# A hybrid streaming encoder step on one core: whole-row cache loads, keys in a weight slot, and x1 through the dense product

## The chip, the core and the metric

The kernel runs on one core of a Trainium2 chip. Its engines are TensorE (PE, matmuls, with a separate weight load PEld), VectorE (DVE), ScalarE (ACT), GpSimd (POOL) and SyncE (SP), which here only issues transfers. Sixteen DMA engines serve the core's queues. The metric is the device time of one execution in microseconds (us).

## The reference

One layer of a streaming encoder is computed for two groups of tokens: 256 frames of a new stream (the prompt) and 8 running streams of 16 frames each (the sample, with 128 cached rows per stream). The width is 1024, the type float32.

```python
h = RMSNorm(x); proj = h @ w_in                  # q, k, v of branches A and B, an indexer, 2 x 1024 gates
oA = attention over the top-k keys that the indexer picks      # 8 heads of 64, rotary
oB = attention over the chunk's band, with a learned bias      # 8 heads of 64
x = x + w_out(sigmoid(gA) * (oA @ w_br_a) + sigmoid(gB) * (oB @ w_br_b))     # called x1 below
h = RMSNorm(x)                                   # PEER: 16384 experts of one neuron, 8 heads
s1, s2 = (h @ w_pq) against two tables of 128 keys             # per head; top 16 of each
e, g = top 16 of the 16 x 16 sums, and their softmax           # per head: 128 experts for a token
a = gelu(dot(u[e], h))
x = x + sum over e of (g * a) * v[e]
```

The sample's attention reads its cached keys and values: `cache_a_k`, `cache_a_v`, `cache_b_k`, `cache_b_v`, each 8 streams x 128 rows x 512 floats (8 heads of 64), 2 MB.

## The kernel before

**Lanes and tiles.** Tokens are worked in three tiles of 128: the prompt's first and second (lanes A and B) and the sample (lane C). Each lane goes through the projection, the two branches, gates, `w_out`, the norm and the queries (the product with `w_pq`, loaded as four pieces pq0 to pq3 of 512 columns, 2 MB each), and DVE then picks the experts (the routing).

**The experts.** For every tile, 128 rows of `peer_u` per token are gathered: POOL issues one gather of 128 x 4 KB for each of a token's 128 experts (L711) into a ring of 6 buffers, and DVE multiplies the row with h and sums it (L1748). That is rows 0 to 383, 128 for each tile. For the sample, rows 384 to 511 gather from `peer_v`, and DVE adds each, scaled, to x1 (L1753). For the two prompt tiles the sum over v is a dense product instead: weights g * a are spread into a matrix of 16384 experts x 128 tokens per tile. That dense build takes 32 groups of 4 tokens per tile: ACT and DVE write one-hot rows (L997, L1004, L1735), PE multiplies them (L1347), ACT copies the result into place (L972). Two PSUM banks take turns, so a group's matmuls wait for the copy of the group two before. When both matrices stand, PE multiplies them with all of `peer_v`: 128 blocks x 4 matmuls into four banks called `wide`, one for each tile and half of the width (L1362). SP streams the blocks through four buffers (L602).

**The order.** Each engine runs a row loop or a step loop, and between its turns it advances generators, one for each piece of work. The piece says in a table at which position its next step may come: `FIRST_AT`, `SECOND_AT`, `SAMPLE_AT` by lane, `QUERY` for the query products, `ROUTE` for the routing, `DENSE` for the dense builds. On DVE and POOL a position is worth four gathered rows; on PE and ACT the tables only order the work. So the tables set each engine's instruction stream by hand, and semaphores do the rest. DVE's part of lane C's branch b is: copy a head pair's queries apart for the 8 streams (L1415), one pair ahead of the position of that pair's scores, and only when PE has scored the pair two before:

```python
yield at["score_" + ab][hp] - 1
v.wait_ge(to(C, "pair_scored"), m - 1)
```

PE's part of a score pair is: transpose the cached keys of that pair (L1034, ACT copies them at L744), then the score matmuls (L1155, L1162). The values' products follow after the softmax (L1200, L1206). The query products are L1310, the router's scores against the key tables L1319.

**Weights and caches.** In the stretch of interest two weight slots of 2 MB take turns (`ring` and a part of `arena` in the rows). The table `LOADS` lists every weight load with its slot; SP issues a load when the slot's previous tenant has had its last use (`last_use`), and stands still until then, so all later transfers of its queue stand too. The caches come in pieces of one head pair: 16 transfers of 512 KB (`cache_load`, L527), each row of a piece 128 floats, 512 bytes. Keys and values have two buffers each (`raw`, `vc`), and a piece waits for the transposes or the products of the piece two before. These pieces stand between the weight loads in SP's order.

**The end.** PE's last matmuls of each bank signal `sums_done`. DVE, when its last row is added (`row_used` 512), signals the sample's store and then adds the four banks of `wide` to x1 (L1764); SP stores y_sample (L605) and then the four quarters of y_prompt (L610).

Of the kernel before, what the change touches and what calls it, by code (L numbers as in the profile page):

```python
# [11 lines left out]
ALU = mybir.AluOpType  # L12
# [3 lines left out]
P = 128  # L16
# [3 lines left out]
SAMPLE = 2  # L20
# [57 lines left out]
class Lane:  # L78


    def __init__(self, name, group, t, hT, qT, kT, keys, values, ikT, iqT, oT, merged, merge_tmp, mergedT, gates, h2T,
# [27 lines left out]
                 values_a=[27.5, 28, 28.5, 29.5], heads_b=26.5, score_b=[29.5, 31, 32.5, 33.5], soft_b=36.5,  # L109
                 values_b=[39, 39.5, 40.5, 41], gates=[34, 35, 38, 41], gate_copy=[37.5, 37.5, 38.5, 41.5],  # L110
# [5 lines left out]
QUERY = dict(first=[-8, -4, -3, -2], second=[25, 27, 29, 31], sample=[55.5, 57.5, 59, 61])  # L116
# [36 lines left out]
def build(nc, i, o):  # L153

    with ExitStack() as ctx:
# [82 lines left out]
        raw = part(0, 2048).rearrange("p (s b c) -> p s b c", s=2, b=STREAMS)  # L238
        kT = [chunks(part(2048 + 1024 * n, 1024), PAIRS) for n in range(2)]
        kcT = part(2048, 2048).rearrange("p (s b c) -> p s b c", s=2, b=STREAMS)  # L240
# [4 lines left out]
        vc = part(4096, 2048).rearrange("p (s b c) -> p s b c", s=2, b=STREAMS)  # L245
# [131 lines left out]
        LOADS += [(owner, name, (n + 1) % 2) for owner in ("second", "sample") for n, name in enumerate(REST)]  # L377
# [4 lines left out]
        def last_use(n):  # L382

            owner, name, _ = LOADS[n]
            if name in NAMES7:
                return f"{owner}_group_done", (NAMES7.index(name) + 1) * (2 if owner == "late" else 1)
# [6 lines left out]
        def weights_dram(name):  # L393
            for group_name, c0, c in GROUPS:
                if name == group_name:
                    return i["w_in"][:, c0:c0 + c].rearrange("(k p) c -> p k c", p=P)
# [61 lines left out]
        def _(sp):  # L458
# [54 lines left out]
            def cache_load(what, n):  # L513

                br, hp = divmod(n, PAIRS)
                src = i[f"cache_{'ab'[br]}_{what}"][0].rearrange("b k h d -> k b (h d)")[:, :, hp * P:hp * P + P]
                if n >= 2:

                    b2, hp2 = divmod(n - 2, PAIRS)
                    if what == "k":  # L520
                        sp.wait_ge(to(C, "transposed"), batch(C, "cache", b2, hp2, 1) + 1)
                    elif n < 6:
                        sp.wait_ge(to(C, "pv_done"), b2 * PAIRS + hp2 + 1)
                    else:
                        sp.wait_ge(to(C, "transposed"), batch(C, "cache", 1, hp, 1) + 1)
                dst = raw if what == "k" or n >= 6 else vc
                sp.dma_start(dst[:, n % 2], src).then_inc(S(f"{what}cache_in{n % 2}"), 16)  # L527
# [29 lines left out]
            sp.wait_ge(to(GL, "heads_ready"), 4)  # L557
            cache_load("k", 0)
            cache_load("k", 1)
# [4 lines left out]
            for name in ("out0", "out1"):  # L564
                weights("second", name)

            sp.wait_ge(to(B, "pv_done"), 2 * PAIRS)
            sp.wait_ge(to(C, "index_done"), 1)
# [12 lines left out]
            cache_load("v", 4)  # L581
            cache_load("v", 5)
            cache_load("k", 6)
            weights("sample", "gate0")
            cache_load("k", 7)
            for name in ("gate1", "gate2", "gate3"):
                weights("sample", name)
                if name == "gate1":
                    cache_load("v", 6)
                    cache_load("v", 7)  # L590
# [13 lines left out]
            sp.wait_ge(S("y_ready"), 1)  # L604
# [1203 lines left out]
```

## Time and profile before

| what | value |
|---|---|
| median of 3 runs | 1311.64 us (1308.47 to 1312.94) |
| the profiled execution's own time | 1311.09 us |
| its span in the trace | 1309.3 us |
| mean granted TensorE clock | 0.907 of full speed |
| busy: PE, DVE, ACT, POOL | 1086.3, 952.7, 318.5, 665.7 us |
| moved by DMA | 460.63 MB, mean 352 GB/s |

Busy times are sums over the whole span, which has stretches of very different kinds: a projection, then work beside the gathers, then the dense build, then the dense product. The shares are therefore read by stretch. A time in square brackets in a row is how long the engine sat idle ahead of it, and behind the arrow stands what ended that.

### The profile page before, as it was taken

Reading aid. Unit: us, or ns where it says so; the run is one execution under the profiler, and the core shown is the slowest. Engines: PE = TensorE matmul, PEld = TensorE weight load, DVE = VectorE, ACT = ScalarE, POOL = GpSimd, SP = SyncE. Lnnn points to the kernel's source line nnn. Section 1 sums busy time; section 2 is a strip of 40 time slices with the busy share of each in tenths; the row PEclk is TensorE's granted clock in tenths of the full one; section 3 lists DMA queues with packets and bytes.
Section 4 is the critical chain, followed back from the end, with each engine's and each line's share of the span. In section 5 each row is a group of like instructions: output and inputs, shape, how many; then the busy total and the mean of one; then the engine's idle time right before and its main releaser. Section 6 shows DMA issues by size and latency. Waiting matters only on the chain.

```text
span 1309.3 us, 12979 instructions
## 1 busy us (share of the span) xinstructions
PE 1086.3 (83%) x4321; PEld 725.8 (55%) x4321; DVE 952.7 (73%) x2063; ACT 318.5 (24%) x844; POOL 665.7 (51%) x570
## 2 busy tenths in 40 slices
PE   6899999897768668564787737799999999999997
PEld 3344673443334567332456736666666666666665
DVE  3621288987699798996887999988966566666666
ACT  1332123232411212031556539920000000000000
POOL 2200058357465665566687565567644554444442
PEclk9999998998979879686887977789999999999999
DMA  9986589859999999999999987789999999999998
GB/s 334 359 304 228 208 307 363 335 204 381 354 372 340 393 331 382 375 382 349 369 375 328 367 314 248 231 309 405 401 410 410 409 410 409 410 409 409 409 409 332
DMA packets 167348, 460.63 MB, mean 352 GB/s; under 512 B 14913, under 2 KB 36849, under 8 KB 167025
## 3 DMA queue, kind: packets, MB, share of 16 engines
q0 software_dynamic: 74784, 271.66, 54.7%
q1 hardware_dynamic: 92496, 188.14, 38.8%
q8 instruction: 34, 0.56, 0.2%
q14 instruction: 34, 0.27, 0.1%
HBM read 453.41 MB, written 6.34 MB: 351 GB/s over the span
## 4 chain that ended last, share of the span: by engine, by line
DMA 39%; PE 25%; DVE 17%; ACT 8%; POOL 4%; SPq 4%; issue 3%; DVEq 0%; ACTq 0%; POOLq 0%
DMA rows_ring<-in_peer_v,expert 16%; DMA rows_ring<-in_peer_u,expert 13%; DVE rows_ring L1748 7%; PE accumA L1062 5%; POOL rows_ring L711 4%; PE accumB L1062 3%; DMA ring<-in_w_in 3%; ACT hot L997 3%; DVE x L1753 2%; PE accumB L1083 2%; PE wide L1310 2%; DMA arena<-in_cache_b_k 2%; PE wide L1222 2%; DMA arena<-in_w_out 2%; ACT arena L744 2%
## 5 line engine op out<-in xcount | busy, mean ns | idle before, releaser
L711 POOL DMA_INDIRECT rows_ring<-in_peer_u,expert x384 | 497.3, 1295 | 335.6 <-DVE dots L1748 240.6
L1748 DVE CUSTOM_DVE_ANT_0 rows_ring<-rows_ring,arena 128x1024 f32<-128x1024 f32 x384 | 459.6, 1224 | 119.3 <-DMA rows_ring<-in_peer_u,expert 116.5
L1362 PE MATMUL wide<-ring,arena 128*128 128x512 f32 x1024 | 441.9, 594 | 0.7 <-issue 0.7
L1362 PEld LDWEIGHTS wide<-ring,arena 128*128 128x128 f32 x1024 | 302.4, 296 | 139.8 <-issue 4.0
L1753 DVE SCALAR_TENSOR_TENSOR x<-rows_ring,dots,x 128x1024 f32<-128x1024 f32 x128 | 164.4, 1285 | 94.3 <-DMA rows_ring<-in_peer_v,expert 93.7
L711 POOL DMA_INDIRECT rows_ring<-in_peer_v,expert x128 | 125.7, 982 | 136.9 <-DVE x L1753 126.5
L1034 PE MATMUL transB<-ident,arena 128*128 128x128 f32 x165 | 31.1, 315 | 45.5 <-ACT arena L744 17.0
L744 ACT ACTIVATE arena<-transB 128x512 f32<-128x512 f32 (+2 forms) x44 | 24.7, 564 | 126.6 <-PE transB L1034 126.6
L1034 PEld LDWEIGHTS transB<-ident,arena 128*128 128x128 f32 x165 | 21.2, 159 | 53.7 <-ACT arena L744 19.6
L1347 PE MATMUL accumA<-arena,hot 128*128 128x128 f32 x128 | 23.0, 337 | 28.6 <-ACT arena L1000 18.4
L1062 PE MATMUL accumA<-ring,arena 128*128 128x512 f32 (+1 forms) x96 | 41.7, 593 | 5.2 <-DMA ring<-in_w_in 3.2
L626 POOL TENSOR_SCALAR ssx<-ssx 128x1 f32<-128x1 f32 x6 | 1.3, 212 | 87.6 <-ACT rows_ring L732 78.8
L1062 PE MATMUL accumA<-arena 128*128 128x512 f32 x80 | 40.8, 670 | 5.4 <-ACT accumA L782 2.7
L1310 PE MATMUL wide<-arena 128*128 128x128 f32 x320 | 41.0, 293 | 0.8 <-ACT arena L744 0.8
L1000 ACT ACTIVATE arena<-arena,turned 128x128 f32<-128x128 bf16 x128 | 41.7, 399 | 0.0
L1310 PEld LDWEIGHTS wide<-arena 128*128 128x128 f32 x320 | 40.6, 210 | 1.0 <-issue 1.0
L997 ACT ACTIVATE hot<-iota,turned 128x128 f32<-128x128 f32 x128 | 40.6, 392 | 0.0
L1347 PEld LDWEIGHTS accumA<-arena,hot 128*128 128x128 f32 x128 | 20.5, 242 | 32.2 <-issue 32.2
L1735 DVE TENSOR_SCALAR gain<-iota,turned 128x128 f32<-128x128 f32 x128 | 35.7, 364 | 3.4 <-PE accumA L1347 3.4
L1347 PE MATMUL transA<-gain,hot 128*128 128x128 f32 x128 | 27.7, 384 | 12.0 <-ACT hot L1004 11.8
L1347 PE MATMUL transA<-arena,hot 128*128 128x128 f32 x128 | 20.5, 310 | 19.1 <-issue 15.2
L1347 PE MATMUL accumA<-gain,hot 128*128 128x128 f32 x128 | 25.2, 358 | 12.7 <-ACT hot L1004 12.7
(297 smaller groups left out, 1410.1 us busy)
## 6 DMA issues: line engine op xcount, KB each, us to landing
ring<-in_peer_v SPq DMA_DIRECT2D x128, 512.0 KB, 6.8
arena<-in_w_in SPq DMA_DIRECT2D x15, 2048.0 KB, 15.7
ring<-in_w_in SPq DMA_DIRECT2D x9, 2048.0 KB
arena<-in_w_pq SPq DMA_DIRECT2D x7, 2048.0 KB, 17.4
ring<-in_w_pq SPq DMA_DIRECT2D x5, 2048.0 KB
arena<-in_w_out SPq DMA_DIRECT2D x4, 2048.0 KB, 14.3
arena<-in_w_br_a SPq DMA_DIRECT2D x3, 2048.0 KB, 13.2
ring<-in_w_br_b SPq DMA_DIRECT2D x3, 2048.0 KB
```

The source lines that it names most:

```text
L711: pool.indirect_dma_start(rowbuf[:, n % ROWS, :], None, u_rows if n < U_ROWS else v_rows, index).then_inc(S(f"rows{n % ROWS}"), 16)
L744: ins = act.activation(dst, src, ACT.Copy)
L997: act.activation(hot2[:, n % 2, j * P:j * P + P], iota[:, :], ACT.Abs, bias=turned[:, 1, tok:tok + 1]).then_inc(S("apart"), 1)
L1000: ins = act.activation(hot1[0][:, g % 2, j * P:j * P + P], both[:, g % 2, 0, :, j], ACT.Copy, scale=turned[:, 2, tok:tok + 1])
L1034: ins = pe.transpose(L.trans[n % count][:, m * P:m * P + P], src, ident[:, :])
L1062: ins = pe.matmul(accum[u % 2][:, 0:GROUPS[g][2]], L.hT[:, c, :], slot_weights(G.name, name)[:, c, :], start=c == 0, stop=c == DC - 1)
L1310: ins = pe.matmul(L.query_banks[k % 2][:, 0:P], slot_weights(L.name, f"pq{q}")[:, c, k * P:k * P + P], L.h2T[:, c, :], start=c == 0, stop= ...
L1347: ins = pe.matmul(built[(g + 1) % 2][:, j * P:j * P + P], hot2[:, n % 2, j * P:j * P + P], hot1[t][:, n % 2, j * P:j * P + P], start=True, ...
L1362: return pe.matmul(wide[:, 2 * t + half, :], dense[t][:, :, b], vblock[:, b % VBLOCKS, half * 512:half * 512 + 512], start=b == 0, stop=b ...
L1735: ins = v.tensor_scalar(hot1[t][:, n % 2, j * P:j * P + P], iota[:, :], turned[:, 0, tok:tok + 1], turned[:, 2, tok:tok + 1], ALU.is_equal ...
L1748: v.tensor_tensor_reduce(row, row, h2[:, t, :], 1.0, 0.0, ALU.mult, ALU.add, dots[:, t, k:k + 1]).then_inc(S("row_used"), 1)
L1753: v.scalar_tensor_tensor(out=x1[:, SAMPLE, :], in0=row, scalar=dots[:, SAMPLE, k:k + 1], in1=x1[:, SAMPLE, :], op0=ALU.mult, op1=ALU.add). ...
```

## The change

**Caches in whole rows.** `cache_a_k`, `cache_a_v` and `cache_b_v` are each loaded as four transfers of two streams with all 512 columns, so that a row is 2 KB; the three share one place, `cached` (16 KB per partition). Branch b's keys are one load of 2 MB into a weight slot, entered in `LOADS` as `keys_b` in slot 0. For that the second tile's pq3 goes from slot 0 to slot 1, behind pq2. The transposed keys `kcT` move to the front of the arena, and a few waits move with them: branch a's values wait for the transposes of all of branch a's keys, branch b's values for the last value product of branch a.

**Positions.** Lane C's `score_b`, `soft_b`, `values_b`, `gates` and `gate_copy` move back by up to 2.5 positions, and the second tile's last query step from 31 to 32.

**x1 through the product.** A new PE piece, `carried`, multiplies x1 of the two prompt tiles with the identity into the four `wide` banks, at position 67 in the second dense build; the product then adds to these banks. DVE's four sums at the end go. ACT copies each finished bank to x1, SP stores the prompt's quarters as they are copied, and y_sample last, when the last row is added.

```diff
-                 values_a=[27.5, 28, 28.5, 29.5], heads_b=26.5, score_b=[29.5, 31, 32.5, 33.5], soft_b=36.5,
-                 values_b=[39, 39.5, 40.5, 41], gates=[34, 35, 38, 41], gate_copy=[37.5, 37.5, 38.5, 41.5],
+                 values_a=[27.5, 28, 28.5, 29.5], heads_b=26.5, score_b=[31.5, 32.5, 33.5, 34.5], soft_b=37,
+                 values_b=[39.5, 40, 40.5, 41], gates=[35, 36.5, 38.5, 41], gate_copy=[38, 38, 39, 41.5],
...
-QUERY = dict(first=[-8, -4, -3, -2], second=[25, 27, 29, 31], sample=[55.5, 57.5, 59, 61])
+QUERY = dict(first=[-8, -4, -3, -2], second=[25, 27, 29, 32], sample=[55.5, 57.5, 59, 61])
...
-        LOADS += [(owner, name, (n + 1) % 2) for owner in ("second", "sample") for n, name in enumerate(REST)]
+        LOADS += [("second", name, (n + 1) % 2) for n, name in enumerate(REST[:-1])] + [("second", REST[-1], 1)]
+        LOADS += [("sample", "keys_b", 0)] + [("sample", name, (n + 1) % 2) for n, name in enumerate(REST)]
...
+            def cache_load(n, pairs=range(PAIRS)):
+
+                src = i["cache_" + ("a_k", "a_v", "b_v")[n]][0].rearrange("b k h d -> k b (h d)")
+                for m in pairs:
+                    if n == 0:
+                        sp.wait_ge(*[(to(B, "logits_done"), 2), (to(B, "logits_done"), 2), (to(C, "index_done"), 1),
+                                     (to(B, "pv_done"), 2 * PAIRS)][m])
+                    elif n == 1:
+                        sp.wait_ge(to(C, "transposed"), batch(C, "cache", 0, PAIRS - 1, 1) + 1)
                     else:
...
+                        sp.wait_ge(to(C, "pv_done"), PAIRS)
+                    sp.dma_start(cached[:, 2 * m:2 * m + 2, :], src[:, 2 * m:2 * m + 2, :]).then_inc(S("cache_in"), 16)
...
-            cache_load("v", 0)
-            cache_load("v", 1)
-            cache_load("k", 2)
-            cache_load("k", 3)
+            cache_load(0, [3])
+            weights("second", "out0")
+            weights("second", "out1")
+            cache_load(0, [2])
             weights("second", "pq0")
             weights("second", "pq1")
-            cache_load("k", 4)
-            cache_load("k", 5)
+            cache_load(1)
             weights("second", "pq2")
-            cache_load("v", 2)
-            cache_load("v", 3)
+            weights("sample", "keys_b")
+            cache_load(2)
             weights("second", "pq3")
...
-            sp.wait_ge(S("y_ready"), 1)
-            sp.dma_start(o["y_sample"].rearrange("b s c -> (b s) c"), x1[:, SAMPLE, :]).then_inc(S("y_stored"), 16)
             for t in range(SAMPLE):
                 for half in range(2):
-                    sp.wait_ge(S("y_ready"), 2 * t + half + 2)
+                    sp.wait_ge(S("prompt_ready"), 2 * t + half + 1)
                     part = slice(half * 512, half * 512 + 512)
                     sp.dma_start(o["y_prompt"][0, cols(t), part], x1[:, t, part]).then_inc(S("y_stored"), 16)
+            sp.wait_ge(S("row_used"), U_ROWS + SLOTS)
+            sp.dma_start(o["y_sample"].rearrange("b s c -> (b s) c"), x1[:, SAMPLE, :]).then_inc(S("y_stored"), 16)
...
+            for t in range(SAMPLE):
+                for half in range(2):
+                    act.wait_ge(S("sums_done"), 2 * t + half + 1)
+                    act.activation(x1[:, t, half * 512:half * 512 + 512], wide[:, 2 * t + half, :], ACT.Copy).then_inc(
+                        S("prompt_ready"), 1)
...
+            def carried():
+
+                yield DENSE[1][0] + 3
+                pe.wait_ge(to(C, "router_copied"), 4)
+                for t in range(SAMPLE):
+                    for half in range(2):
+                        pe.matmul(wide[:, 2 * t + half, :], ident[:, :], x1[:, t, half * 512:half * 512 + 512],
+                                  start=True, stop=False, skip_group_check=True)
...
-                                 start=b == 0, stop=b == BLOCKS - 1)
+                                 start=False, stop=b == BLOCKS - 1, skip_group_check=True)
...
-            for t in range(SAMPLE):
-                for half in range(2):
-                    v.wait_ge(S("sums_done"), 2 * t + half + 1)
-                    part = x1[:, t, half * 512:half * 512 + 512]
-                    signal(v.tensor_tensor(part, wide[:, 2 * t + half, :], part, ALU.add), "y_ready")
```

**SP's order around the second tile's query weights, before.** A load into `ring` is slot 0, one of 128x8x512 into `arena` slot 1.

```order
L467 DMA arena<-in_w_pq 128x8x512
L467 DMA ring<-in_w_pq 128x8x512
L527 DMA arena<-in_cache_b_k 128x8x128 x2
L467 DMA arena<-in_w_pq 128x8x512
L527 DMA arena<-in_cache_a_v 128x8x128 x2
L467 DMA ring<-in_w_pq 128x8x512
L527 DMA arena<-in_cache_b_v 128x8x128 x2
L527 DMA arena<-in_cache_b_k 128x8x128
L467 DMA arena<-in_w_in 128x8x512
```

The same place after:

```order
L471 DMA arena<-in_w_pq 128x8x512
L471 DMA ring<-in_w_pq 128x8x512
L528 DMA arena<-in_cache_a_v 128x2x512 x4
L471 DMA arena<-in_w_pq 128x8x512
L471 DMA ring<-in_cache_b_k 128x8x512
L528 DMA arena<-in_cache_b_v 128x2x512 x4
L471 DMA arena<-in_w_pq 128x8x512
L471 DMA arena<-in_w_in 128x8x512
```

The last of the four query loads (pq3) went from slot 0 to slot 1 and now stands behind all of branch b's keys and values; the sample's first gate weights stand right behind it.

**PE, from the last value pairs of branch a to the second score pair of branch b, before.** One query load gives two blocks of accumA and transA rows.

```order
L1034 MATMUL transB<-ident,arena 128x128 x4
L1200 MATMUL accumB<-arena 64x128 x2
L1206 MATMUL accumB<-arena 64x16 x16
L1034 MATMUL transB<-ident,arena 128x128 x8
L1155 MATMUL wide<-arena 128x128 x2
L1162 MATMUL wide<-arena 128x128 x16
L1310 MATMUL accumA<-arena 128x128 x8
L1310 MATMUL transA<-arena 128x128 x8
L1319 MATMUL accumA<-cT,arena 128x128 x4
L1034 MATMUL transB<-ident,arena 128x128 x8
L1155 MATMUL wide<-arena 128x128 x2
L1162 MATMUL wide<-arena 128x128 x16
```

The same place after:

```order
L1191 MATMUL accumB<-arena 64x128 x2
L1197 MATMUL accumB<-arena 64x16 x16
L1302 MATMUL accumA<-arena 128x128 x8
L1302 MATMUL transA<-arena 128x128 x8
L1311 MATMUL accumA<-cT,arena 128x128 x4
L1022 MATMUL transB<-ident,ring 128x128 x8
L1147 MATMUL wide<-arena 128x128 x2
L1154 MATMUL wide<-arena 128x128 x16
L1302 MATMUL accumA<-arena 128x128 x8
L1302 MATMUL transA<-arena 128x128 x8
L1022 MATMUL transB<-ident,ring 128x128 x8
L1147 MATMUL wide<-arena 128x128 x2
```

The second half of pq2 now comes ahead of the first score pair, and the first half of pq3 ahead of the second pair, which stood ahead of both halves of pq3 before.

**DVE, around row 136, after.** L1682 to L1685 are the end of a routing step, L1415 is the fourth query copy of branch b, L1748 a gathered row (two instructions). Before, the copy stood four rows earlier, behind L1668 of the same routing step, and the rows below it followed L1685 at once.

```order
L1682 TENSOR_TENSOR arena<-arena 128x512
L1682 TENSOR_TENSOR arena<-arena 128x256
L1682 TENSOR_TENSOR arena<-arena 128x128
L1683 TENSOR_TENSOR keys<-arena 128x64
L1685 SCALAR_TENSOR_TENSOR expert<-keys 128x32
L1415 COPY arena<-arena 128x8x16
L1748 ISA rows_ring,dots<-rows_ring,arena 128x1024
L1748 ISA dots 128x1
```

The copy waits for the second score pair (`pair_scored` 6), as before. In the second dense build the four `carried` matmuls stand between its 11th and its 12th group on PE, `L1349 MATMUL wide<-x,ident 128x512 x4` in the changed program.

## Rows read from the trace of the kernel before

**Rows 1.** The page's 40 slices: busy tenths of DVE.

```profile
DVE  3621288987699798996887999988966566666666
```

**Rows 2.** Stretches: us; busy PE, PEld, DVE, ACT, POOL; PE clock, DMA share, GB/s.

```profile
340.00:560.00 220.00, 152.92 (x1127) 110.99 (x1126) 191.69 (x494) 44.76 (x98) 130.49 (x97) 0.84 0.99 359
...
784.00:860.00 76.00, 52.94 (x256) 45.33 (x256) 72.51 (x199) 72.97 (x192) 45.10 (x35) 0.72 0.75 238
864.00:1302.00 438.00, 437.99 (x1020) 300.67 (x1019) 292.14 (x433) 5.28 (x8) 220.78 (x212) 1.00 1.02 403
```

**Rows 3.** Waits of DVE in 340 to 560: us, times, longest us.

```profile
DVE rows_ring L1748 <- DMA rows_ring<-in_peer_u,expert: 19.7, 17, 3.6
```

**Rows 4.** Waits of ACT in 784 to 860, same columns.

```profile
ACT arena L972 <- PE transA L1347: 1.7, 1, 1.7
```

**Rows 5.** Timeline of PE: start us, us, line, operation, count, [idle before <-releaser].

```profile
384.31 6.27 PE L1222 MATMUL accumA<-ring,arena 128*128 128x512 f32 x8 [7.76 <-DVE arena L1597]
...
810.89 2.06 PE L1347 MATMUL transA<-gain,hot 128*128 128x128 f32 x8 [0.24 <-ACT hot L1004]
...
860.21 20.14 PE L1362 MATMUL wide<-ring,arena 128*128 128x512 f32 x42 [0.73 <-issue]
```

**Rows 6.** The page's costliest groups: count, busy us, mean ns, idle before.

```profile
L1362 PE MATMUL wide<-ring,arena 128*128 128x512 f32 x1024 | 441.9, 594 | 0.7 <-issue 0.7
```

**Rows 7.** Timeline of all engines at the end, 1285 to 1310.

```profile
1284.47 17.68 PE L1362 MATMUL wide<-ring,arena 128*128 128x512 f32 x40
...
1295.18 8.23 DVE L1753 SCALAR_TENSOR_TENSOR x<-rows_ring,dots,x 128x1024 f32<-128x1024 f32 x6 [0.80 <-DMA rows_ring<-in_peer_v,expert]
1303.50 0.34 SPq L605 DMA_DIRECT2D out_y_sample<-x  x1
1303.56 2.48 DVE L1764 TENSOR_TENSOR x<-wide,x 128x512 f32<-128x512 f32 x4
1304.28 2.23 SPq L610 DMA_DIRECT2D out_y_prompt<-x  x4
```

**Rows 8.** The tile y_prompt: from a store's issue to its landing.

```profile
DMA to landing us min/median/max: 2.6/2.7/2.8
```

**Rows 9.** Timeline of ACT in the second dense build.

```profile
813.06 0.58 ACT L972 ACTIVATE arena<-transA 128x512 f32<-128x512 f32 x1
```

**Rows 10.** DMA queues in 353 to 358: packets, MB, share of 16 engines.

```profile
q1 hardware_dynamic: 464, 0.25, 16.8%
```

**Rows 11.** DMA queues in 492 to 504, same columns.

```profile
q1 hardware_dynamic: 918, 1.82, 39.9%
```

**Rows 12.** Timeline of PE, 481 to 545.

```profile
481.92 1.95 PE L1310 MATMUL transA<-arena,ring 128*128 128x128 f32 x16
...
495.03 1.06 PE L1206 MATMUL accumB<-arena 128*64 128x16 f32 x32
...
507.75 0.60 PE L1034 MATMUL transB<-ident,arena 128*128 128x128 f32 x4
...
510.85 1.95 PE L1162 MATMUL wide<-arena 64*128 64x128 f32 x32
512.73 2.05 PE L1310 MATMUL accumA<-arena,ring 128*128 128x128 f32 x16
514.62 1.95 PE L1310 MATMUL transA<-arena,ring 128*128 128x128 f32 x16
...
541.14 1.11 PE L1034 MATMUL transB<-ident,arena 128*128 128x128 f32 x4 [11.74 <-DMA arena<-in_cache_b_k]
```

**Rows 13.** DMA queues in 556 to 570, same columns as rows 10.

```profile
q1 hardware_dynamic: 1274, 2.40, 48.5%
```

**Rows 14.** Timeline of DVE, 520 to 528.

```profile
521.85 0.19 DVE L1685 SCALAR_TENSOR_TENSOR expert<-keys 128x32 uint32<-128x32 f32 x1
...
525.10 1.22 DVE L1748 CUSTOM_DVE_ANT_0 rows_ring<-rows_ring,arena 128x1024 f32<-128x1024 f32 x1 [0.38 <-DMA rows_ring<-in_peer_u,expert]
...
527.03 1.22 DVE L1748 CUSTOM_DVE_ANT_0 rows_ring<-rows_ring,arena 128x1024 f32<-128x1024 f32 x1 [0.70 <-DMA rows_ring<-in_peer_u,expert]
```

More of the change, by code:

```diff
@@ L243, in build @@
         cikT = part(4096, 1024).rearrange("p (b c) -> p b c", b=STREAMS)
-        vc = part(4096, 2048).rearrange("p (s b c) -> p s b c", s=2, b=STREAMS)
+        cached = part(2048, 4096).rearrange("p (b c) -> p b c", b=STREAMS)
         hT_second = chunks(part(6144, 1024), DC)
@@ L384, in last_use @@
             owner, name, _ = LOADS[n]
+            if name == "keys_b":
+                return "sample_transposed", batch(C, "cache", 1, PAIRS - 1, 1) + 1
             if name in NAMES7:
@@ L393, in weights_dram @@
         def weights_dram(name):
+            if name == "keys_b":
+                return i["cache_b_k"][0].rearrange("b k h d -> k b (h d)")
             for group_name, c0, c in GROUPS:
@@ L563, in _ @@
             load_bias(bias[:, 1], P, 127, "sample_bias_in")
[L564 to L568, printed above, removed]
-            cache_load("v", 0)
-            cache_load("v", 1)
-            cache_load("k", 2)
-            cache_load("k", 3)
+            cache_load(0, [3])
+            weights("second", "out0")
+            weights("second", "out1")
+            cache_load(0, [2])
             weights("second", "pq0")
             weights("second", "pq1")
-            cache_load("k", 4)
-            cache_load("k", 5)
+            cache_load(1)
             weights("second", "pq2")
-            cache_load("v", 2)
-            cache_load("v", 3)
+            weights("sample", "keys_b")
+            cache_load(2)
             weights("second", "pq3")
[L581 to L586, printed above, removed]
+            for name in ("gate0", "gate1", "gate2", "gate3"):
                 weights("sample", name)
-                if name == "gate1":
-                    cache_load("v", 6)
-                    cache_load("v", 7)
             weights("sample", "br_a")
@@ L959, in put @@
                     elif t == 0 and first == 4 * TOKENS:
-                        act.wait_ge(to(C, "pair_scored"), 2 * PAIRS)
+                        act.wait_ge(to(C, "pv_done"), 2 * PAIRS)
                     elif t == 0 and first == 12 * TOKENS:
                         act.wait_ge(to(C, "logits_read"), 2)
-                    elif t == 0 and first == 0:
-                        act.wait_ge(to(C, "pv_done"), 2 * PAIRS)
                     elif t == 0 and first == 22 * TOKENS:
@@ L1145, in scores @@
                         yield AT["sample"]["score_" + "ab"[br]][hp]
-                        pe.wait_ge(S(f"kcache_in{n % 2}"), 16 * (n // 2 + 1))
+                        if br:
+                            weights_wait(pe, "sample", "keys_b")
+                        else:
+                            pe.wait_ge(S("cache_in"), 64)
+                        stored = slot_weights("sample", "keys_b") if br else cached
                         for half in range(2):
-                            transposes(C, ("cache", br, hp, half), [raw[:, n % 2, b]
+                            transposes(C, ("cache", br, hp, half), [stored[:, b, hp * P:hp * P + P]
                                                                     for b in range(4 * half, 4 * half + 4)])
@@ L1205, in values @@
                             p0 = odd * 2 * P + b * NEW
-                            ins = pe.matmul(out, cached[:, n % 2, b, HD * odd:HD * odd + HD], probT[:, hp % 2, p0:p0 + NEW],
+                            ins = pe.matmul(out, cached[:, b, hp * P + HD * odd:hp * P + HD * odd + HD],
+                                            probT[:, hp % 2, p0:p0 + NEW],
                                             start=False, stop=b == STREAMS - 1, skip_group_check=True)
```

29 lines of the change are left out of this document (5 added, 24 removed).

## The prediction

> **What bounds the kernel now.** I read the busy slices first [rows 1], then a table of stretches [rows 2], then in each stretch what its busiest engine waits for. VectorE (DVE) is near nine tenths in the slices from 340 us on [rows 1]; in 340 to 560 it is busy 191.7 of 220 us [rows 2]. Everything up to 784 hangs on its progress through the gathered rows, since all engines place their work by it. Of its 28 idle us there, 19.7 are waits for gathered rows [rows 3]. In 784 to 860 ScalarE (ACT) binds: 73.0 busy of 76 us [rows 2], building the second dense weight matrix, 32 groups at 2.3 us; it waits 1.7 us for PE there [rows 4]. From 860.2 [rows 5] to 1302.15 TensorE (PE) binds: 1024 records of the dense product, 441.9 us, with 0.7 us of idle ahead of them [rows 6], at the 2.4 GHz level (1.00) [rows 2]. The row gathers end just behind: DVE's last row is added at 1303.41, and only then come the four sums of the prompt tiles and their stores, up to 1309.3 [rows 7]. So a microsecond that DVE or ACT loses before 860 arrives at the end whole, and one that PE loses in spare time costs nothing, unless DVE or ACT waits for that PE work.
>
> **The tail: -2.7 us.** Now the four sums wait for the last row, run on DVE from 1303.56 to 1306.04, and each is stored; the last store is issued near 1306.5 and lands 2.7 us later [rows 7, 8]: 5.9 us from the last row to the end. After the change ACT copies each quarter as PE finishes it. PE finishes the last at 1302.15 [rows 7]; a copy of such a tile took 0.58 us [rows 9], so that store goes out before 1303.1. Last comes the sample store, which waits for the last row: 0.1 us, 0.35 for the issue, 2.7 to land [rows 7, 8] = 3.15 us. Saved: 5.9 - 3.15 = 2.7. The copies lie beside the last rows; without this cover they would cost 0.6.
>
> **x1 multiplied into the banks: +3.5 us.** The four new matmuls of 128x512 are 8 records, on PE between the 11th and the 12th group of the second dense build. Eight records of that shape took 6.27 us mostly at the 1.2 GHz level [rows 5]; at 441.9 / 1024 = 0.43 us [rows 6] they take 3.5. PE has gaps there, but ACT needs the 12th group at once: it starts at 810.89, 0.24 us after the 11th has ended, and takes 2.06 us [rows 5], and ACT's copy of it starts at 813.06 [rows 9], 0.1 us later. With eight records between, the 12th group starts between 814.2 and 816.9 instead. If it then runs at the upper level, in half of 2.06 us, it ends at 815.2 to 818, and the copy, which stands in ACT's queue ahead of all its later groups, waits 2.2 to 5 us. ACT has no slack afterwards [rows 4], so the product starts that much later. I take 3.5, near the middle, as the mean clock of the stretch is 0.72 [rows 2], between the levels. The low end is 0, if ACT's queue had room that the trace does not show.
>
> **Fewer, longer packets: 0, from -6 to +5.** All 16 cache loads change from 512-byte to 2 KB rows, 8.4 MB together. In a stretch with the old kind the hardware queue moved 0.25 MB for 16.8% of 5 us [rows 10], 3.4 us of the engines per MB; in one with 2 KB rows 1.82 MB for 39.9% of 12 us [rows 11], 2.6 us. The difference times 8.4 is 6 us, the most that gathers can gain. The other side: old packets took 16.8% of the engines from the gathers, the new ones 40% while they run. 8.4 MB at 152 GB/s (1.82 MB in 12 us) are 55 us of such stretches; with row waits at their mean density, 19.7 in 220 us [rows 3], that is +5. I take 0: DVE bound the stretch either way. The Trainium skill's page DMA: Bandwidth & Descriptors (Specifications) puts the smallest transfer at line rate at 512 B; by that the old rows lost nothing and the low end is 0 instead of -6. The trace disagrees, 3.4 against 2.6 us per MB.
>
> **The moved loads: +9.8, less 1.1.** This is the term that decides. Branch b's keys now take a weight slot, so the second tile's last query weights (pq3) go to the other slot, behind pq2, and stand in SP's queue behind keys_b and the four pieces of branch b's values. Step by step, on the old clock:
> - keys_b may go when pq1's products are done: 483.87 [rows 12]. The values' pieces wait for the last value product of branch a, 496.09 [rows 12]. pq3 waits for pq2's last product, now directly behind it: 496.1 + 3.8 = 500.
> - The three loads are 6.3 MB. At 152 GB/s [rows 11] they need 41 us from 483.9, at 171 (2.40 MB in 14 us) [rows 13] 37 us: pq3 is in at 521 to 525. I take 523.
> - PE meets pq3 in front of the second score pair of branch b. It does half of pq3's products, 512.73 to 516.57 = 3.8 us, then the pair with its transposes, 507.75 to 512.80 = 5.05 us [rows 12]. The pair is done at 523 + 3.8 + 5.0 = 531.8.
> - DVE's fourth query copy of branch b waits for that pair. It stood four rows earlier before; now it stands right behind the routing step that ended at 522.0 [rows 14]. DVE waits 531.8 - 522.0 = 9.8 us (7.5 to 12 by the two rates; 0 below, 19 above by the rivals), and queued behind it are all rows, the routing and the softmax.
> While DVE stands, up to six rows arrive; the next two waits for rows, 0.38 and 0.70 us [rows 14], go: -1.1. The 11.7 us that PE lost on the old key load at 541 [rows 12] go too, but DVE did not need that work before its softmax, so this is worth nothing. The other loads of the stretch lie behind DVE's rows and routing; if one came late it would first cost PE time.
>
> **Sum.** -2.7 + 3.5 + 0 + 9.8 - 1.1 = +9.5 us on a span of 1309.3 and a profiled time of 1311.09: 1320.6. The median of the runs is 0.55 higher, so 1321.1.
>
> **The rivals.**
> *Faster: the loads come in time.* If pq3 is in by 513.2, DVE never waits; that needs 6.3 MB in 29.3 us, 215 GB/s. No stretch read here has that beside gathers (152 and 171), but when the ring of six rows is full the gathers pause and the queue has the engines alone. Then -2.7 stays, the 6 us of engine time may pay in part, and a build that hides x1's matmuls costs nothing: 1311.6 - 2.7 - 4 = 1305. By the page's 512-byte rule the 4 would be missing, 1309. The point that decides is pq3's landing against 513.2.
> *No difference.* The stall is about 1 us, or DVE catches it up from its waits for rows (19.7 us in the first stretch alone): -2.7 + 3.5 + 0 gives 1312, from 1308 to 1315.5.
> *Slower still.* The gathers keep the hardware queue near 130 GB/s and the row waits rise by 5: pq3 in at 532, a stall of 19: 1311.6 - 2.7 + 3.5 + 5 + 19 - 1.1 = 1335.
> *The rows are long only on paper,* and the pieces take as long to land as before: this is the stall again, larger, and counts with the third.
>
> **How the numbers follow.** Forecast 0.56 (1315.6 to 1328), no difference 0.22, faster 0.16, slower still 0.06. A measurement of this kernel tells 0.3%, 3.9 us, from no change. Faster by more than that: 0.16; within: 0.22; slower: 0.56 + 0.06 = 0.62. The range leaves out most of the faster case and the last: 1306.5 to 1328.5.
>
> **What the profile will show.** Right: a DVE wait of 7 to 12 us on a PE score matmul near row 136, PE waiting on a pq load just ahead of it, one ACT gap of 2 to 5 us in the second dense build, product start near 872, end 3.2 us behind the last row. Wrong: pq3 landed before PE reached it, or the DVE copy found its pair done; or the build in an unbroken 2.3 us beat. If DVE's waits for rows fall by more than 5 us in 340 to 560, the packet term was mis-sized.

## The result, and the profile after

The changed kernel takes 1318.36 us (median of 14 runs, 1309.14 to 1323.52), the kernel before, run beside it, 1308.70 (14 runs, 1303.74 to 1317.24). The ratio is 1.0066, interval 1.0042 to 1.0091: slower by 0.4 to 0.9%. The profiled execution has a span of 1319.2 us, 9.9 more than before.

DVE's slices, against [rows 1]:

```profile
DVE  3621287886789797698787999888956666666566
```

The two slices from 495 to 561 us, an 8 and a 9 before, are now a 7 and a 6. The table of stretches, against [rows 2], with the dense build and the dense product at their new times:

```profile
340.00:560.00 220.00, 137.30 (x1100) 101.39 (x1100) 174.90 (x463) 44.65 (x98) 118.65 (x92) 0.82 0.90 337
...
796.00:873.00 77.00, 54.56 (x264) 45.36 (x264) 71.70 (x193) 72.67 (x192) 44.04 (x34) 0.76 0.73 233
877.00:1315.00 438.00, 436.64 (x1017) 299.71 (x1016) 293.86 (x436) 7.66 (x12) 220.38 (x212) 1.00 1.02 406
```

DVE is busy 16.8 us less in 340 to 560, and the DMA engines moved 337 GB/s instead of 359. The build and the product are what they were, only later. The waits of DVE in 340 to 800 (us, times, longest) name the place:

```profile
DVE rows_ring L1748 <- DMA rows_ring<-in_peer_u,expert: 45.1, 43, 5.3
DVE arena L1415 <- PE wide L1154: 18.5, 1, 18.5
```

One wait of 18.5 us is new: the query copy of branch b (L1415) for the score matmuls (L1154). (L1415 makes branch a's copies too, some 100 us earlier; a sum over the line can hold a wait of theirs.) DVE's timeline there, against [rows 14], shows which copy it is, the one behind the routing step:

```profile
520.83 0.19 DVE L1685 SCALAR_TENSOR_TENSOR expert<-keys 128x32 uint32<-128x32 f32 x1
539.53 0.23 DVE L1415 COPY arena<-arena 128x128 f32<-128x128 f32 x1 [18.51 <-PE wide L1154]
```

PE's timeline, against [rows 12], has the first score pair, pq3's first half, and the second pair:

```profile
504.97 1.95 PE L1154 MATMUL wide<-arena 64*128 64x128 f32 x32
528.77 3.78 PE L1302 MATMUL accumA<-arena 128*128 128x128 f32 x16 [21.86 <-DMA arena<-in_w_pq]
532.35 2.32 PE L1302 MATMUL transA<-arena 128*128 128x128 f32 x16
...
537.46 1.95 PE L1154 MATMUL wide<-arena 64*128 64x128 f32 x32
```

and SP's issues of keys_b, the four pieces of branch b's values, pq3 and the sample's first gate weights:

```profile
483.62 0.37 SPq L471 DMA_DIRECT2D ring<-in_cache_b_k  x1
495.85 1.91 SPq L528 DMA_DIRECT2D arena<-in_cache_b_v  x4
500.54 0.37 SPq L471 DMA_DIRECT2D arena<-in_w_pq  x1
543.21 0.37 SPq L471 DMA_DIRECT2D arena<-in_w_in  x1
```

So pq3, issued at 500.54, was in at 528.77, PE idled 21.86 us for it with the second pair queued behind, and DVE idled 18.5 us for the pair. The table of stretches (columns as above) gives the granted clock of PE's idle time and of the products behind it:

```profile
507.00:528.00 21.00, 0.00 (x0) 0.00 (x0) 13.58 (x43) 0.83 (x2) 10.59 (x8) 0.55 0.92 354
528.80:532.50 3.70, 3.70 (x17) 3.70 (x18) 0.00 (x0) 0.00 (x0) 0.00 (x0) 0.50 0.00 0
```

The first products behind the idle time ran at 0.50, the lower of TensorE's two levels.

In the second dense build, ACT's timeline has the first one-hot rows and the one gap that is new:

```profile
795.52 1.28 ACT L980 ACTIVATE hot<-iota,turned 128x128 f32<-128x128 f32 x4
...
827.38 0.60 ACT L955 ACTIVATE arena<-transA 128x512 f32<-128x512 f32 x1 [2.22 <-PE transA L1339]
```

and PE's, against [rows 5], the x1 matmuls just ahead of that gap and the first of the product:

```profile
822.46 4.00 PE L1349 MATMUL wide<-x,ident 128*128 128x512 f32 x8
...
873.50 11.96 PE L1362 MATMUL wide<-ring,arena 128*128 128x512 f32 x27 [0.69 <-ACT arena L955]
```

The end, against [rows 7]:

```profile
1306.50 9.62 DVE L1753 SCALAR_TENSOR_TENSOR x<-rows_ring,dots,x 128x1024 f32<-128x1024 f32 x7 [0.95 <-DMA rows_ring<-in_peer_v,expert]
...
1309.15 5.48 SPq L593 DMA_DIRECT2D out_y_prompt<-x  x4
...
1313.68 0.60 ACT L1006 ACTIVATE x<-wide 128x512 f32<-128x512 f32 x1 [1.12 <-PE wide L1362]
1316.15 0.33 SPq L595 DMA_DIRECT2D out_y_sample<-x  x1
```

The prompt's stores are issued before the last row is done at 1316.12, and only the sample's store lies behind it: 3.1 us to the end instead of 5.9. PE is done with the product near 1313.6, ahead of the last row, as it was before (1302.2, the row at 1303.4).

The 9.9 us, from the marks of both traces: +18.5 for the wait; the build begins at 795.52 instead of 783.48, which is +12.0, 6.5 less than the wait; from there to the product's first matmul 78.0 us instead of 76.7, +1.3; the last row ends 12.7 later, not 13.3, -0.6; the tail -2.8.

### The profile page after: what moved, and what is told of

It is laid out like the page before. It is cut to its first block, busy times and chain, and to the rows that moved or that the text cites. A ratio compares the mean times of both kernels' runs of the same rounds, so it can differ in the third digit from the quotient of the medians.

```text
span 1319.2 us, 12990 instructions
## 1 busy us (share of the span) xinstructions
PE 1082.4 (82%) x4329; PEld 722.8 (55%) x4329; DVE 950.5 (72%) x2059; ACT 321.2 (24%) x848; POOL 652.3 (49%) x570
## 4 chain that ended last, share of the span: by engine, by line
DMA 39%; PE 23%; DVE 21%; ACT 7%; POOL 6%; issue 4%; SPq 1%; DVEq 0%; ACTq 0%; POOLq 0%
DMA rows_ring<-in_peer_v,expert 16%; DMA rows_ring<-in_peer_u,expert 15%; DVE rows_ring L1748 9%; POOL rows_ring L696 5%; PE accumA L1050 4%; PE accumB L1050 3%; DMA ring<-in_w_in 3%; DVE x L1753 3%; PE wide L1302 2%; ACT hot L980 2%; DMA arena<-in_w_pq 2%; PE accumB L1071 2%; ACT arena L729 1%; DMA bias_rows<-arena 1%; ACT hot L987 1%
## 5 line engine op out<-in xcount | busy, mean ns | idle before, releaser
L696 POOL DMA_INDIRECT rows_ring<-in_peer_u,expert x384 | 483.5, 1259 | 359.7 <-DVE dots L1748 266.0
L1748 DVE CUSTOM_DVE_ANT_0 rows_ring<-rows_ring,arena 128x1024 f32<-128x1024 f32 x384 | 460.1, 1223 | 113.5 <-DMA rows_ring<-in_peer_u,expert 110.3
L1022 PE MATMUL transB<-ident,arena 128*128 128x128 f32 x133 | 25.1, 315 | 34.7 <-ACT arena L729 19.1
L1339 PE MATMUL accumA<-arena,hot 128*128 128x128 f32 x128 | 22.3, 329 | 24.6 <-issue 13.3
L1022 PEld LDWEIGHTS transB<-ident,arena 128*128 128x128 f32 x133 | 17.1, 159 | 41.7 <-ACT arena L729 20.4
L1339 PE MATMUL transA<-arena,hot 128*128 128x128 f32 x128 | 24.1, 348 | 18.8 <-issue 16.9
L1339 PE MATMUL accumA<-gain,hot 128*128 128x128 f32 x128 | 26.7, 374 | 13.8 <-ACT hot L987 13.8
## 6 DMA issues: line engine op xcount, KB each, us to landing
ring<-in_w_in SPq DMA_DIRECT2D x9, 2048.0 KB, 16.9
ring<-in_w_pq SPq DMA_DIRECT2D x4, 2048.0 KB, 16.3
arena<-in_w_br_a SPq DMA_DIRECT2D x3, 2048.0 KB, 13.3
```

What stands on the lines that cost most here:

```text
L696: pool.indirect_dma_start(rowbuf[:, n % ROWS, :], None, u_rows if n < U_ROWS else v_rows, index).then_inc(S(f"rows{n % ROWS}"), 16)
L1022: ins = pe.transpose(L.trans[n % count][:, m * P:m * P + P], src, ident[:, :])
L1339: ins = pe.matmul(built[(g + 1) % 2][:, j * P:j * P + P], hot2[:, n % 2, j * P:j * P + P], hot1[t][:, n % 2, j * P:j * P + P], start=True, ...
L1748: v.tensor_tensor_reduce(row, row, h2[:, t, :], 1.0, 0.0, ALU.mult, ALU.add, dots[:, t, k:k + 1]).then_inc(S("row_used"), 1)
```

## The experiments

Where the build begins is read from one trace for each kernel. Such readings differ by a few us for one program: the kernel with both mends, traced twice, begins it at 776.02 and 778.41, and the one with pq3's products behind three pairs, the same program up to there, at 781.28.

### Pq3 ahead of the values

```diff
             weights("sample", "keys_b")
-            cache_load(2)
             weights("second", "pq3")
+            cache_load(2)
```

> The changed kernel with one swap in SP's order: pq3 ahead of branch b's values. Theory (the loss is VectorE's wait for the second score pair, which waits for pq3): pq3 is issued at 500.5 as before but has only its own 2 MB ahead of it, at 146 GB/s 14.4 us, so it lands near 515 instead of 528.7; the pair is done near 526, VectorE reaches its copy near 521, and its wait falls from 18.5 us to about 5 (2 to 8). The second dense build begins 7 to 10 us earlier than in the changed kernel (795.5), and the time is 1309 to 1312. Rival (the longer packets starve the gathers, the wait is only where that shows): waits for rows take its place, and the time stays above 1315.

Median 1308.65 us (12 runs), ratio to the kernel before 0.9968 (0.9942 to 0.9993). PE's timeline and DVE's waits of this kernel:

```profile
516.22 3.78 PE L1302 MATMUL accumA<-arena 128*128 128x128 f32 x16 [6.67 <-DMA arena<-in_w_pq]
```

```profile
DVE rows_ring L1748 <- DMA rows_ring<-in_peer_u,expert: 44.5, 45, 4.4
DVE arena L1415 <- PE wide L1154: 5.8, 2, 3.6
```

The two waits of L1415, from DVE's timeline, are branch a's last copy and branch b's fourth:

```profile
428.15 0.23 DVE L1415 COPY arena<-arena 128x128 f32<-128x128 f32 x1 [2.12 <-PE wide L1154]
527.61 0.23 DVE L1415 COPY arena<-arena 128x128 f32<-128x128 f32 x1 [3.64 <-PE wide L1154]
```

PE had pq3 at 516.2, near the 515 worked out; the wait in question is 3.6 us instead of 18.5, and the build begins at 782.88, 12.6 earlier, more than expected. One swapped line in SP's order took the whole loss away and a little more. No wait for rows took the wait's place, so that rival fell.

### Pq3's products behind three score pairs

```diff
-QUERY = dict(first=[-8, -4, -3, -2], second=[25, 27, 29, 32], sample=[55.5, 57.5, 59, 61])
+QUERY = dict(first=[-8, -4, -3, -2], second=[25, 27, 29, 33.5], sample=[55.5, 57.5, 59, 61])
```

> The changed kernel with the second tile's last query step at 33.5 instead of 32: PE does three score pairs of branch b ahead of pq3's products. The transfers stay as they are, pq3 still lands near 528.7. Theory (PE's written order ties VectorE to pq3): VectorE's wait of 18.5 us for the second pair goes to 0 to 1 us, PE still idles some 10 us or more on pq3, and the second dense build begins 10 to 12.5 us earlier, near 784; time 1305 to 1309. Rival (the landing itself is the loss, through the routing or the gathers): VectorE waits elsewhere for 8 us or more, the time stays above 1315.

Median 1307.14 us (12 runs), ratio 0.9964 (0.9936 to 0.9992). The same two views:

```profile
530.80 3.45 PE L1302 MATMUL accumA<-arena 128*128 128x128 f32 x16 [2.54 <-DMA arena<-in_w_pq]
```

```profile
DVE rows_ring L1748 <- DMA rows_ring<-in_peer_u,expert: 46.4, 47, 4.1
...
DVE arena L1415 <- PE wide L1154: 0.4, 1, 0.4
```

The 0.4 us are branch a's again, and branch b's fourth copy waits for nothing:

```profile
427.78 0.23 DVE L1415 COPY arena<-arena 128x128 f32<-128x128 f32 x1 [0.44 <-PE wide L1154]
523.70 0.28 DVE L1415 COPY arena<-arena 128x128 f32<-128x128 f32 x1
```

Here pq3 is as late as in the changed kernel, and it costs nothing: the wait is gone, the build begins at 781.28. It was not the late landing that cost, but what PE's order had put behind it. PE's idle time on pq3 was 2.5 us where 10 or more were expected; the three pairs ran until 528 and filled it.

### The four matmuls apart

```diff
-                yield DENSE[1][0] + 3
-                pe.wait_ge(to(C, "router_copied"), 4)
                 for t in range(SAMPLE):
                     for half in range(2):
+                        yield DENSE[1][0] + 3 + t + half / 2
+                        pe.wait_ge(to(C, "router_copied"), 4)
                         pe.matmul(wide[:, 2 * t + half, :], ident[:, :], ...
```

> The changed kernel with the four matmuls of x1 apart, one behind every second group of the second dense build (positions 67, 67.5, 68, 68.5). Theory: each lies in PE's gap of 0.2 to 1.2 us behind a group; ScalarE's one wait of 2.2 us there falls to 0 to 1 us in all, and from ScalarE's first one-hot of the build to the first product matmul it is 76.7 us as before the change, instead of 78.0. Rival (the stretch is longer for other reasons): it stays at 78. The time itself moves by about 1 us, less than a run tells.

One run, 1316.73 us. PE's timeline in the build:

```profile
820.12 1.38 PE L1349 MATMUL wide<-x,ident 128*128 128x512 f32 x2
821.34 1.05 PE L1339 MATMUL transA<-gain,hot 128*128 128x128 f32 x8
...
868.83 16.43 PE L1362 MATMUL wide<-ring,arena 128*128 128x512 f32 x34 [0.69 <-ACT arena L955]
```

ACT's gap there is gone. It began the build at 793.19, so it is 75.6 us to the product, 2.3 less than in the changed kernel and 1.1 less than before. The wait for the score pair is there again, 19.1 us, and the time stays up.

### x1 and the tail alone

The kernel before with `carried`, ACT's copies and the stores at the end as the change has them, and its own caches, positions and loads:

```diff
+                yield DENSE[1][0] + 3
+                pe.wait_ge(to(C, "router_copied"), 4)
+                for t in range(SAMPLE):
...
+                    act.activation(x1[:, t, half * 512:half * 512 + 512], wide[:, 2 * t + half, :], ACT.Copy).then_inc(
+                        S("prompt_ready"), 1)
...
-                    signal(v.tensor_tensor(part, wide[:, 2 * t + half, :], part, ALU.add), "y_ready")
```

> The kernel before with only the second half of the change: x1 through the product's banks, the copies by ScalarE, the sample's store last; caches, positions and loads as before. Theory: the end lies 3.1 us behind the last row instead of 5.9, the build takes 1 to 3.5 us more, together -2 to +1 us: 1306.5 to 1309.5. Rival (x1 in the build is what costs): 1312 or more. VectorE has no wait for a score pair near row 136 in either.

Median 1311.85 us (12 runs) beside 1311.63 for the kernel before, ratio 0.9995 (0.9972 to 1.0017). The tail is short here too (last row done at 1303.19, span 1306.2 us); from the first one-hot to the product it is 76.7 us, as before. So this half shortened the tail as it said it would, its cost in the build was not seen, and in all it is worth less than a measurement can tell. It is not where the loss is.

### Both mends

Pq3's products behind three pairs, and the matmuls apart:

```diff
-QUERY = dict(first=[-8, -4, -3, -2], second=[25, 27, 29, 32], sample=[55.5, 57.5, 59, 61])
+QUERY = dict(first=[-8, -4, -3, -2], second=[25, 27, 29, 33.5], sample=[55.5, 57.5, 59, 61])
...
-                yield DENSE[1][0] + 3
...
+                        yield DENSE[1][0] + 3 + t + half / 2
```

> Both mends together: pq3's products behind three score pairs, and x1's four matmuls apart. Theory: no wait of VectorE for a score pair (under 1 us), the second dense build in 76 to 77 us with no wait of ScalarE over 0.5 us, the end 3 to 3.5 us behind the last row: 1305 to 1308, a ratio of 0.994 to 0.997 to the kernel before. Rival (what was gained is the draw of the runs): 0.998 to 1.002.

> The kernel with both mends once more, beside the one with 256-byte rows on the same chip. Theory: a ratio of 0.993 to 0.998 to the kernel before, as in its first runs. Rival (the first runs were a lucky draw): 0.998 to 1.002.

Medians 1302.77 and 1303.19 us (12 runs each), ratios 0.9952 (0.9922 to 0.9982) and 0.9953 (0.9927 to 0.9980): faster than the kernel before on both chips (the changed kernel was not run beside them). DVE's copies of branch b wait for no score pair, as expected; the 2.7 and 2.6 us that L1415 still waits in the two traces are at branch a's last copy, near 425 us. From the first one-hot to the product it is 75.7 us in both traces.

### Pq3 ahead of the values in that kernel

```diff
             weights("sample", "keys_b")
-            cache_load(2)
             weights("second", "pq3")
+            cache_load(2)
```

> The first mend of e5 doubled: pq3 also ahead of branch b's values in SP's order. Theory: VectorE no longer hangs on pq3, so its earlier landing (near 517 instead of 531) is worth nothing: the time within 2 us of e5, PE's idle time on pq3 gone. Rival (the queue's order matters beyond that wait, by the next loads): 3 us or more faster.

Median 1303.53 us (12 runs), ratio 0.9963 (0.9938 to 0.9987), beside 1302.77. With PE's order mended, an earlier pq3 is worth nothing that these runs can tell.

### DVE's copies later

```diff
-                            yield at["score_" + ab][hp] - 1
+                            yield at["score_" + ab][hp] + (1 if br else -1)
```

> The changed kernel with VectorE's query copies of branch b two positions, eight rows, later; transfers and PE's order as they are, pq3 still lands near 528. Theory (a wait of VectorE costs its length less some 4 us that it wins back): the fourth copy comes some 12 us later and waits 4 to 8 us instead of 18.5, the softmax (which needs the fourth pair, near 554) waits 2 to 6 us that it did not wait before, together 8 to 12; the second dense build begins near 789, between the 781.3 of e2 and the 795.5 of the changed kernel, time 1312 to 1316. Rival (the wait only shows where the late landing hurts otherwise): the build begins at 794 or later, time 1317 or more.

Median 1312.71 us (12 runs), ratio 1.0026 (0.9997 to 1.0056). DVE's waits in 340 to 800:

```profile
DVE arena L1574 <- PE wide L1154: 3.1, 1, 3.1
...
DVE arena L1415 <- PE wide L1154: 2.3, 1, 2.3
```

The 2.3 us are again at branch a's last copy:

```profile
430.63 0.23 DVE L1415 COPY arena<-arena 128x128 f32<-128x128 f32 x1 [2.35 <-PE wide L1154]
```

So branch b's copies wait for nothing, where 4 to 8 us were expected for the fourth, and the softmax (L1574) waits 3.1. The build begins at 785.39, earlier than expected, the time is in its range: most of the wait was covered by eight more rows, part moved to the softmax, the next to need a score pair. That the build begins 10 us earlier with pq3 as late as ever (PE had it at 532.07) speaks against the rival.

### Shorter rows

The kernel with both mends, and branch a's and branch b's values in the same places but by head pair, or by single head (8 transfers each; shown is the edit by head pair):

```diff
-                    sp.dma_start(cached[:, 2 * m:2 * m + 2, :], src[:, 2 * m:2 * m + 2, :]).then_inc(S("cache_in"), 16)
+                    part = (slice(None), slice(2 * m, 2 * m + 2), slice(None)) if n == 0 else \
+                        (slice(None), slice(None), slice(m * P, m * P + P))
+                    sp.dma_start(cached[part], src[part]).then_inc(S("cache_in"), 16)
```

> The last kernel with the eight transfers of branch a's and branch b's values taken by head pair instead of by two streams: the same 4 MB into the same places with the same waits, but in rows of 512 bytes. The packet term alone, half of it. Theory (VectorE bounds the stretch, packet length costs 0): VectorE's waits for rows in 340 to 780 stay within 3 us of those of the kernel with 2 KB rows, and the time within 2 us. Rival (short rows take engine time from the gathers): 4.2 MB x 0.8 us = 3 us of engine time more, waits for rows and time 3 us or more longer. Second rival (long rows starve gathers): 3 us or more shorter.

> The kernel with both mends, with branch a's and branch b's values taken by single heads: the same 4 MB with the same waits, in 16 transfers with rows of 256 bytes, so that the suspected cost of short rows is doubled. In 432 to 447 the 512-byte rows took 3.4 us of the engines per MB, the 2 KB rows 2.7. Theory now (short rows cost engine time, and that reaches the end): with twice the packets at the same time for one, 6.8 us per MB, 4.2 MB x 4.1 = 17 us of engine time over the 2 KB rows, time 5 to 15 us above the kernel with both mends run beside it. Rival (the 4 to 6 us between 512-byte and 2 KB rows were the draw of the runs, VectorE hides it): within 2 us of it.

With 512-byte rows the median is 1308.68 us, ratio 0.9996 (0.9976 to 1.0016), beside 1302.77 with 2 KB rows. With 256-byte rows it is 1311.00, ratio 1.0008 (0.9982 to 1.0034), beside 1303.19. So half of the cache bytes in short rows cost 5.9 and 7.8 us by the medians, 3.3 and 8.3 by the means, where at most 2 were expected of the first. The intervals of the second pair do not overlap, so that VectorE does not hide rows of 256 bytes; those of the first overlap by 0.0006, and with 9 to 20 us between the fastest and the slowest run of a series of 12 the cost of 512-byte rows is likely and not shown. The hardware queue while the values of branch a came in (packets, MB, share of 16 engines), with 2 KB rows (432 to 447), 512 bytes (432 to 447) and 256 bytes (443 to 457):

```profile
q1 hardware_dynamic: 1312, 2.52, 44.9%
```

```profile
q1 hardware_dynamic: 3654, 2.34, 53.0%
```

```profile
q1 hardware_dynamic: 6299, 1.78, 58.1%
```

That is 15 x 0.449 / 2.52 = 2.7 us of the engines per MB, then 15 x 0.530 / 2.34 = 3.4, then 14 x 0.581 / 1.78 = 4.6. (Other loads share these windows: a packet had 1921, 640 and 283 bytes on average.) The price for one packet falls with its size, so the 6.8 expected for the last was too much, though its 7.8 us of time lie in the range of 5 to 15. SP's issue of branch b's values in the same three kernels:

```profile
495.99 1.90 SPq L528 DMA_DIRECT2D arena<-in_cache_b_v  x4
```

```profile
496.28 12.41 SPq L530 DMA_DIRECT2D arena<-in_cache_b_v  x4
```

```profile
505.87 19.27 SPq L530 DMA_DIRECT2D arena<-in_cache_b_v  x8
```

The short rows hold SP's queue for 12 and 19 us instead of 1.9. (The same four transfers with 2 KB rows, issued right behind pq3, held it for 7.0 us in the first experiment, so the rows are not all of it.) How their cost reaches the end is not settled. A later pq3 is not it: PE idles 5.7 and 11.4 us for it in the two kernels with short rows, but no copy and no softmax of the sample's branch b waits in DVE. DVE's waits for rows in 340 to 800 are 44.1 and 47.7 us in the two traces with 2 KB rows, 48.2 with 512 bytes and 50.9 with 256: in the right order, but two traces of one kernel differ as much. One lead is that from the end of the routing step near 590 to 600 us to the build, these waits are 28.0 and 29.3 us with short rows and 22.0 to 26.7 in the other ten traces.

## Why the prediction came out as it did

The sign and the sum were forecast (+9.5 us; +9.7 by the medians, 5.5 to 11.9 by the ratio's interval), and the deciding step, a stall of DVE at the fourth query copy behind a late pq3, is what the trace and the first two experiments show. But that the sum is near is luck: several terms were mis-sized, and the errors cancelled.

**The moved loads, +9.8: right in mechanism, the wait measured 18.5.** "I take 523" for pq3's landing failed: PE had it at 528.8. The rates used, 152 to 171 GB/s, were not at fault. The hardware queue in 484 to 523 and in 523 to 528.7 (packets, MB, share of 16 engines):

```profile
q1 hardware_dynamic: 3137, 6.23, 43.5%
```

```profile
q1 hardware_dynamic: 31, 0.06, 2.6%
```

By 523 it had moved 6.23 of the 6.29 MB, at 160 GB/s; the last 31 packets trickled in over the next 5.7 us, and PE must wait for the last. Why they came so late stays open; in the two traces of both mends PE began on pq3 at 524.8 and 524.1, without idling for it. The 3.8 us for half of pq3's products failed too: they took from 528.77 to 534.5, 5.7 us, as PE came out of its idle time at the lower clock level. The pair behind it took 4.9, as read. So the pair was done at 539.4 instead of 531.8. DVE came to the copy at 521.0, one us sooner than assumed. The rival priced at 19 us of stall was the nearer one for the wait, and wrong for the time.

**What DVE wins back, -1.1: some -2 from the stall, in a difference of -6.5.** The ends of two routing steps mark the same places of DVE's program in every trace: one just ahead of the copy [rows 14], and the second one after it, before and after:

```profile
593.18 0.19 DVE L1685 SCALAR_TENSOR_TENSOR expert<-keys 128x32 uint32<-128x32 f32 x1
```

```profile
605.73 0.19 DVE L1685 SCALAR_TENSOR_TENSOR expert<-keys 128x32 uint32<-128x32 f32 x1
```

Of the 6.5, 1.0 was there ahead of the copy (520.8 against 521.9), and 0.5 came behind the second mark; neither is more than traces of one program differ by. Between the marks it is 84.9 us instead of 71.3, +13.6 for a wait of 18.5: the waits for rows there (3.5 us, of which the prediction counted the next two) and the softmax's (1.2) are gone. But most of that goes without a stall too: in the four traces where the fourth copy waits for nothing (pq3's products behind three pairs, 2 KB rows) it is 68.0 to 69.0 us, 68.6 on average, with 1.3 to 2.2 us of waits for rows and none of the softmax; in the other kernel with the old loads, x1 alone, it is 71.1. So some 2.7 us are a gain of the change that the prediction put at nothing ("this is worth nothing" of the old key load, with the softmax's wait behind it), and the stall itself costs 16.3 of its 18.5. A wait of 3.6 (pq3 ahead of the values) costs 1.4 by the same measure, one of 19.1 (the matmuls apart) 16.9. Some 2 us are paid out of waits for rows, the rest arrives whole, nearly as "arrives at the end whole" and the -1.1 had it.

**x1 into the banks, +3.5: measured +1.3.** The eight records took 4.0 us, as bounded, and ACT waited 2.2 us, the low end. Of that only 1.3 showed, as ACT's last wait of the build for PE, the 1.7 of [rows 4], fell to 0.8, before and after:

```profile
859.51 0.60 ACT L972 ACTIVATE arena<-transA 128x512 f32<-128x512 f32 x1 [1.68 <-PE transA L1347]
```

```profile
872.85 0.60 ACT L955 ACTIVATE arena<-transA 128x512 f32<-128x512 f32 x1 [0.76 <-PE transA L1339]
```

PE ran that last group in 1.16 us instead of 2.08, which the x1 matmuls have no part in (with DVE's copies later and x1 in the build the last wait is 1.7 again). The block's own cost changes from trace to trace with the granted clock: ACT waits 0.95 us where PE had 1.00 and took 3.6 us (pq3's products behind three pairs, x1 alone), 2.2 at 0.89 and 4.0 us here, 3.0 at 0.75 and 4.75 us (DVE's copies later).

**The tail, -2.7: measured -2.8,** by the steps named.

**The packets, taken as 0: probably too high, and for a reason that does not hold.** In the changed kernel nothing can be told from it, since the stall covers it. Long rows for the values alone are worth some 3 to 6 us against 512 bytes (by means and medians, not clear of the spread), and some 8 against 256 bytes, which is clear of it. The reason given, "DVE bound the stretch either way", does not hold against that. The two costs from the rows, 3.4 and 2.6 us per MB, were confirmed (3.4 and 2.7), and the sum by them is 4.2 MB x 0.7 = 3 us. The Trainium skill's page DMA: Bandwidth & Descriptors (Specifications) puts the smallest transfer at line rate at 512 bytes; the traces disagree, 3.4 us per MB there against 2.7 at 2 KB. The same page of the Trainium skill (Why small descriptors are slow) names a fixed overhead of some 3 cycles for a packet beside one for each 32 bytes: by that, an estimate from the page, 512-byte rows cost 19 / 16 against 67 / 64, 13% more than 2 KB. The traces agree on the direction, with 24 to 27% (3.40 against 2.74 and 2.67).

With what was measured the sum reads 18.5 - 6.5 + 1.3 - 0.6 - 2.8 = 9.9 us; 9.8 - 1.1 + 3.5 + 0 - 2.7 came near it because a wait sized too small met gains sized too small, among them the 2.7 that were put at nothing and some 2 us that are the draw of two traces.

## What to carry to other kernels

When a load moves to another slot, ask first which instruction stands behind its user in the in-order engines: here a weight that nobody needed early was multiplied ahead of a score pair that the bounding engine needed, and moving the transfer by one place or the products by two pairs turned 0.7% slower into 0.3 to 0.4% faster. Price a stall between marks of the program, against a trace of the same kernel without it: here some 2 us were paid out of waits that were there already, the rest in full. A sum of waits over a line of code can mix two places, so look at when each was. And a change that bundles a gain with a placement can hide the gain: with the order mended the kernel is 0.5% faster than before, and probably not without the longer rows of the values.

## What the runs showed of the hardware that was not expected

Beside the gathers, rows of 512 bytes cost the DMA engines 3.4 us per MB where 2 KB rows cost 2.7 and 256-byte rows 4.6, and they hold the issuing queue itself: 12.4 us for four transfers that take 1.9 with 2 KB rows (7.0 right behind a load of 2 MB). Three loads of 2 MB, 99% of them in by 523, were complete only at 528.8: the last 31 packets took 5.7 us. After 21.9 us without work PE began its next products at a granted clock of 0.50, and 16 records took 3.78 us instead of 2.05. Once the transfers were in and the six row buffers full, the DMA engines stood idle: from 527 to 541 the two queues took 0.6% of them, so a stall of the engine that frees buffers is transfer time lost too.
